# Where the mLSTM gates' scans, maxima and exponentials stand among the tiles of the second pooling half

### What is the reference?

```python
a_pool, z_pool, q, k, v, o, z_m, i_pre, f_pre, g_pool, g_mlstm = split_projection(proj)
y_pool = multiscale_pool(pool_buf, a_pool, ...) * silu(z_pool)   # window means, per-group linear map, scale
ig = i_pre + gb[:N_HEADS]
lf = log_sigmoid(f_pre + gb[N_HEADS:])
# per chunk of the mLSTM, with the running maximum m:
b = cumsum(lf)
m_t = maximum(b + m, max(b_t - b_s + ig_s))
w_state = exp(b_last - b + ig - m_new)
decay = exp(b_last + m - m_new)
h = num / maximum(abs(den), exp(-m_t))
```

### What does the change do?

On ScalarE, `gate_logs` and `gate_exps` are cut into single functions, and these stand ahead of tiles 1, 2, 7, 8 and 9 instead of 1 and 5. On VectorE, `gate_scans`, `gate_maxima` and `gate_columns` are cut in the same way, and the pieces stand ahead of tiles 3, 4, 5, 6, 7, 8, 9, 11 and 13. On TensorE, `decays` moves from tile 9 to 10 and `columns` from 9 to 12. The instructions are the same; `mnew` of the samples is computed earlier.

```diff
 # TensorE
             for t in range(18):
                 if t < 17:
                     tokens("a", 1, t)
-                if t == 9:
+                if t == 10:
                     decays()
                 if t > 0:
                     pool_step(1, t - 1)
-                if t == 9:
+                if t == 12:
                     columns()
 # ScalarE
         def gate_logs():
             e.wait_ge(act_pj, pj_read(("gate", 3)))
             e.activation(out=lfR[:, :], in_=lfR[:, :], func=AF.Exp).then_inc(act_ef, 1)
+
+        def gate_logs_2():
             e.wait_ge(act_ef, 1)
             e.activation(out=lfR[:, :], in_=lfR[:, :], func=AF.Ln, bias=1.0, scale=1.0).then_inc(act_lf, 1)
 
-        def gate_exps():
+        def gate_exp_decays():
             e.wait_ge(dve_dec, 1)
             e.activation(out=dec[:, :], in_=dec[:, :], func=AF.Exp).then_inc(act_dec, 1)
+
+        def gate_exp_weights():
             e.wait_ge(dve_w, 1)
             e.activation(out=G3[0:4, :], in_=igR[:, :], func=AF.Exp, bias=LNK, scale=1.0).then_inc(act_w, 1)
+
+        def gate_exp_thresholds():
             e.wait_ge(dve_thr, 1)
             e.activation(out=G3[32:36, :], in_=lfR[:, :], func=AF.Exp, bias=math.log(EPS), scale=2.0).then_inc(act_thr, 1)
...
             for t in range(18):
                 if t == 1:
                     gate_logs()
-                if t == 5:
-                    gate_exps()
+                if t == 2:
+                    gate_logs_2()
+                if t == 7:
+                    gate_exp_decays()
+                if t == 8:
+                    gate_exp_weights()
+                if t == 9:
+                    gate_exp_thresholds()
                 if t < 17:
                     pool_a(1, t)
 # VectorE
             e.tensor_tensor_scan(out=nbR[:, :], data0=rmR[:, :], data1=lfR[:, :], initial=0.0, op0=ALU.mult, op1=ALU.add).then_inc(*own.up())
+
+        def gate_lasts():
             e.wait_ge(own.sem, own.n)
             e.tensor_tensor(out=igR[:, :], in0=igR[:, :], in1=nbR[:, :], op=ALU.add).then_inc(*own.up())
...
+
+        def gate_tops():
             e.wait_ge(own.sem, own.n)
             e.tensor_reduce(out=gm[:, 1:17], in_=by_chunk(igR), axis=AX.X, op=ALU.max).then_inc(*own.up())
...
             e.tensor_tensor(out=dec[:, :], in0=mprev[:, :], in1=mx[:, :], op=ALU.subtract).then_inc(dve_dec, 1)
+            e.tensor_tensor(out=mnew[:, 17:33], in0=mx[:, 17:33], in1=nbl[:, 17:33], op=ALU.subtract).then_inc(dve_mnew, 1)
+
+        def gate_weights():
             e.tensor_tensor(out=by_chunk(igR), in0=by_chunk(igR), in1=mx[:, 1:17].unsqueeze(2).to_broadcast([4, 16, 128]), op=ALU.subtract).then_inc(*own.up())
...
+
+        def gate_thresholds():
             e.tensor_tensor(out=by_chunk(lfR), in0=by_chunk(nbR), in1=mx[:, 1:17].unsqueeze(2).to_broadcast([4, 16, 128]), op=ALU.subtract).then_inc(*own.up())
...
-        def gate_columns():
+        def gate_spread():
             e.wait_ge(pe_decb, 1)
             e.tensor_copy(out=decb[:, :], in_=ST[:, 0:132]).then_inc(dve_decb, 1)
+
+        def gate_columns():
             e.wait_ge(pe_wcol, 1)
             e.tensor_copy(out=wcol[:, :], in_=ST[:, 256:392]).then_inc(dve_wcol, 1)
...
             for t in range(1, 18):
                 if t == 3:
                     gate_scans()
+                if t == 4:
+                    gate_lasts()
                 if t == 5:
+                    gate_tops()
+                if t == 6:
                     gate_maxima()
+                if t == 7:
+                    gate_weights()
                 if t == 8:
+                    gate_thresholds()
+                if t == 9:
                     gate_decays()
                 pool_out(1, t - 1)
-                if t == 9:
+                if t == 11:
+                    gate_spread()
+                if t == 13:
                     gate_columns()
```

More of the change, by code:

```diff
@@ L1219, in gate_maxima @@
             e.tensor_tensor(out=by_meta(lfR), in0=by_meta(nbR), in1=mx[:, 0:1].to_broadcast([4, 16]), op=ALU.subtract).then_inc(dve_thr, 1)
-            e.tensor_tensor(out=mnew[:, 17:33], in0=mx[:, 17:33], in1=nbl[:, 17:33], op=ALU.subtract).then_inc(dve_mnew, 1)
         def gate_decays():
```

### What does the profiler show before the change?

One profiled execution on the slowest core, in us unless ns is written; L12 is line 12 of the kernel. 1 busy time (PEld: TensorE's weight loads), 2 busy tenths in 40 slices (PEclk: granted clock), 3 DMA queues, 4 the chain that ended last, 5 costly groups with the idle time before them and its releaser, 6 DMA issues.

```text
span 1545.4 us, 27835 instructions; the slowest of 8 cores (1521.8 to 1545.4 us)
## 1 busy us (share of the span) xinstructions
PE 1403.4 (91%) x8234; PEld 654.8 (42%) x8392; DVE 747.3 (48%) x1472; ACT 665.8 (43%) x1283; POOL 411.2 (27%) x390
## 2 busy tenths in 40 slices
PE   4788698999998999998999998999966999799997
PEld 2444354444443444444444443444422445344453
DVE  2342523756674765574576564575650222124335
ACT  3544313655564555555565554555540111012112
POOL 3110001434443433352343352343340000000001
PEclk9899789999999999999999999999987999899998
DMA  9696024676889966699877799776698226724416
GB/s 181 154 188 100 16 75 95 154 169 164 197 176 207 220 169 170 166 194 222 200 174 169 173 200 205 177 195 172 166 200 198 83 85 142 179 82 165 159 42 204
DMA packets 135995, 246.90 MB, mean 160 GB/s; under 512 B 9099, under 2 KB 48907, under 8 KB 135834
## 3 DMA queue, kind: packets, MB, share of 16 engines
q1 hardware_dynamic: 95758, 205.70, 50.0%
q0 software_dynamic: 40096, 39.41, 17.9%
HBM read 191.11 MB, written 94.11 MB: 185 GB/s over the span
## 4 chain that ended last, share of the span: by engine, by line
PE 76%; DMA 12%; issue 4%; DVE 4%; ACT 2%; POOL 1%; SPq 1%; DVEq 0%; ACTq 0%; POOLq 0%
PE PJ L568 28%; PE PJ L584 6%; DMA ring<-w_in 6%; PE CU L628 3%; PE NUM L692 3%; PE CU L871 3%; PE PJ L871 3%; PE CU L636 2%; PE PJ L844 2%; PE NUM L844 2%; PE CU L844 2%; PE SN L871 2%; PE CU L796 1%; DMA yspE<-yTE 1%; PE ST L673 1%
## 5 line engine op out<-in xcount | busy, mean ns | idle before, releaser
L568 PE MATMUL PJ<-ring,hnT 128*128 128x512 bf16 x2216 | 519.0, 381 | 14.8 <-DMA ring<-w_in 12.7
L568 PEld LDWEIGHTS PJ<-ring,hnT 128*128 128x128 bf16 x2256 | 217.5, 98 | 261.4 <-issue 21.0
L1272 DVE SCALAR_TENSOR_TENSOR Css<-Css,decb,CU 128x512 f32<-128x512 f32 x256 | 179.9, 744 | 125.9 <-PE CU L636 122.3
L1262 DVE SCALAR_TENSOR_TENSOR Cst<-Cst,decb,CU 128x512 f32<-128x512 f32 x256 | 179.8, 744 | 114.5 <-remote 96.1
L1518 POOL TENSOR_SCALAR to<-to 128x512 f32<-128x512 f32 x64 | 95.5, 1493 | 341.2 <-ACT to L955 341.2
L1018 ACT ACTIVATE Cbf<-Cst,decb 128x512 bf16<-128x512 f32 x256 | 170.3, 714 | 14.3 <-DVE Cst L1260 11.7
L1063 ACT ACTIVATE GR<-zs,sm 128x512 f32<-128x512 f32 x64 | 46.2, 722 | 234.6 <-POOL sm L1525 234.6
L1501 POOL CAST Csb<-Css 128x2048 bf16<-128x2048 f32 x64 | 120.7, 1886 | 10.6 <-DMA Css<-sC 10.6
L584 PE MATMUL PJ<-hnT,ring 128*128 128x512 bf16 x500 | 112.8, 383 | 9.0 <-ACT qT L955 8.4
L1521 POOL TENSOR_TENSOR zs<-to,zs 128x512 f32<-128x512 f32 x64 | 81.4, 1272 | 42.4 <-ACT zs L955 42.1
L1492 POOL TENSOR_SCALAR rs<-ss 128x1 f32<-128x1 f32 (+1 forms) x34 | 6.6, 193 | 288.3 <-ACT sqy L1138 203.3
(11 more groups left out here) (298 smaller groups left out, 2017.0 us busy)
## 6 DMA issues: line engine op xcount, KB each, us to landing
Css<-sC SPq DMA_DIRECT2D x64, 1024.0 KB, 10.6
C_s<-Css SPq DMA_DIRECT2D x64, 1024.0 KB, 8.0
ring<-w_in POOLq DMA_DIRECT2D x28, 1024.0 KB, 20.6
yTs<-ysp SPq DMA_DIRECT2D x32, 512.0 KB, 6.7
xt<-xp SPq DMA_DIRECT2D x16, 512.0 KB, 7.4
ysp<-yTb SPq DMA_DIRECT2D x16, 512.0 KB, 2.8
ypS<-ypsp SPq DMA_DIRECT2D x32, 256.0 KB, 3.9
xr<-xp SPq DMA_DIRECT2D x16, 512.0 KB, 5.2
```

The source lines that it names most:

```text
L568: ins = e.matmul(out=b[:, :], lhsT=hnT[:, kc, c0:c1], rhs=w[:, kc, :], start=(kc == 0), stop=(kc == 7))
L1262: e.scalar_tensor_tensor(out=cst[:, dc, :], in0=cst[:, dc, :], scalar=decb[:, 4 * c + h:4 * c + h + 1], in1=CU[n % 2][:, :], op0=ALU.mult, ...
L1272: e.scalar_tensor_tensor(out=cst[:, r, :], in0=cst[:, r, :], scalar=decb[:, dcol:dcol + 1], in1=CU[n % 2][:, :], op0=ALU.mult, op1=ALU.add ...
```

### How long did it take before?

| | |
|---|---|
| time, median of 3 runs | 1544.14 us (1535.96 to 1570.65) |
| span of the profiled execution, slowest core | 1545.4 us |
| spans of the 8 cores | 1521.8 to 1545.4 us |
| TensorE busy | 1403.4 us (91%) |
| VectorE busy | 747.3 us (48%) |
| ScalarE busy | 665.8 us (43%) |
| GpSimd busy | 411.2 us (27%) |
| granted TensorE clock, mean of the core | 0.966 |
| chain that ended last, TensorE's share | 76% |
| TensorE busy from 139 to 225 us | 66.08 of 86.00 us |
| granted clock from 139 to 225 us | 0.82 |

### What was predicted before the run?

TensorE was taken to set the second pooling half's pace if VectorE and ScalarE empty its banks in time. 12 us gained, 2 to 3 us back roughly paid by clock, net 11 us: 1533 us, range 1521 to 1546.

### What happened to the run time?

The kernel now needs 1.0% less time.

The changed kernel takes 1525.26 us (median of 6 runs, 1522.66 to 1530.2), the kernel before 1538.7 us over its 6 runs (1535.61 to 1570.65). The ratio is 0.9897 with a 95% interval of 0.9863 to 0.993, that is 1.03% faster, about 15.8 us (1538.7 x 0.0103), with an interval of 10.8 to 21.1 us. The two medians lie 13.4 us apart, which is inside it. 1533 us were predicted. In some executions, here and in the experiments, the cores of one die or of both show a lower granted clock and take longer, so traces are read on cores that don't show it.

What follows compares the result with a forecast made beforehand.

Steps and rivals of the forecast that it cites:

- The 8.6 us wait goes: Second pooling half, tile 5: ScalarE's copy to `abf` no longer stands behind the three exponentials, so TensorE's 8.6 us wait should go.
- VectorE's cast of tile 4 comes at about 162 us, most of the 3.2 us wait for `pooled` stays.: Tile 4 on VectorE: cast still behind scan, sum, maxima and three casts, at about 162 us; most of 3.2 us stays.
- Between exponential and logarithm one copy gets through, worth about 2 of the 3.7 us at tile 1.: ScalarE's two functions over `lfR`: one copy passes between them, saving about 2 of TensorE's 3.7 us wait for `abf`.
- The later place of the column products spares the 1.5 us wait for `decb`.: Column products on TensorE: placed later, they should spare their wait for `decb`, some 1.5 us.
- A second pair of table loads and new waits around tiles 7 to 9 take 2 to 3 us back.: ScalarE's table loads, 1.3 us each, and 2.3 us pieces meeting 2.2 us tiles at tiles 7 to 9: 2 to 3 us back.
- Roughly paid by a higher clock after a shorter pause.: TensorE's clock in the second pooling half: a shorter pause keeps it higher, roughly paying the 2 to 3 us taken back.
- TensorE is busy through what follows, so the gain reaches the end.: After the second pooling half: TensorE is busy through nearly all that follows, so the net 11 us should reach the end.
- The opposite case, 1550 us: Table loads and waits hold copies of tiles 7 to 9, each piece stops TensorE, heads absorb the rest: about 1550 us.

### Why was the prediction right, and where a step missed?

The kernel went from 1538.7 to 1525.3 us; the ratio of the times makes it 1.03% faster, about 15.8 us, and the medians lie 13.4 us apart. The main cause is that the gate work no longer keeps TensorE waiting in the second pooling half: that half shrank from 113.5 to 98.8 us, with 11.8 us less idle TensorE and 3.8 us less time lost at a lower clock. The prediction said 11 us and 1533 us from the same cause. The measured time lies inside its range of 1521 to 1546 us, and 7.7 us below 1533. Of these, 5.4 us are the starting value: 11 us were taken from 1544.14 us, the median of three runs, where six runs give 1538.7. The rest is the net of the sum, which was too small. By its own terms the sum comes to 12 and not 11 us, as the 2 to 3 us that it took back were to be paid by the clock.

- **"The 8.6 us wait goes"** (TensorE's longest, for ScalarE's copy `abf` of tile 5). Right. It is absent from the trace after. It had two causes one behind the other: with ScalarE's exponentials moved from tile 5 to 7 alone, the half was only 1.0 us shorter (112.5 us), as a wait of 6.0 us for `ypb` behind VectorE's block of maxima and subtractions appeared. With VectorE's block moved from tile 5 to 6 as well, still nothing laid out singly, it was 6.0 us shorter (107.5 us). That is the largest single part of the gain, and it comes from place, behind the sixteen products that follow tile 4, and not from cutting.
- **"VectorE's cast of tile 4 comes at about 162 us, most of the 3.2 us wait for `pooled` stays."** The cast came at 162.14 us, but that the number agrees is luck: the prediction was read from a core whose half begins at 131.9 us, and the half of the core measured begins at 134.8 us. Counted from the start of the half, 30 us were predicted and 27.3 us measured (median of the cores), because the scan starts 16.5 us in and not 18, and from its start to the cast pass 10.9 us and not 12. The wait of 3.2 us became 2.5 + 2.3 us, so it grew by 1.6 us on the slowest cores instead of shrinking a little. In kernels that both have exponential and logarithm together, the first product over 512 columns starts 31.2 us into the half with the scans in one block and 30.9 us with them laid out, so cutting them brought some 0.4 us if anything.
- **"Between exponential and logarithm one copy gets through, worth about 2 of the 3.7 us at tile 1."** The wait fell to 1.4 us, by 2.3 us. With exponential and logarithm put back together, the half took only 1.4 us more, as part of what the first wait loses the later wait for `pooled` gives back. The mechanism was right and the size a little high.
- **"The later place of the column products spares the 1.5 us wait for `decb`."** The wait is gone. With the column products put back at tile 9 the half took 2.5 us more, with waits of 1.5 us for `decb` and 1.1 us for `DM`; the second isn't in the kernel before, and comes from the decays being computed a tile later in the changed one.
- **"A second pair of table loads and new waits around tiles 7 to 9 take 2 to 3 us back."** This is the step that failed. Both loads are in the trace, 1.28 us each, and TensorE waits for nothing over 0.3 us there. The three exponentials stand between copies to `abf`, so that the copies are at most 3.4 us apart, which the banks in hand cover. With the three together ahead of tile 7, and VectorE's pieces together ahead of tile 6, TensorE waited 3.9 us and the half took 4.7 us more; with VectorE's together alone it took 98.9 us, no more than changed (ScalarE's together alone was not run). So cutting ScalarE's block is worth 4.7 us against that place in one block, and the prediction had priced the pieces as if part of that wait stayed.
- **"Roughly paid by a higher clock after a shorter pause."** The clock gave 3.8 us (9.2 to 5.4 us lost), and as there was nothing to pay for, it came on top. Before, TensorE did almost nothing for some 12 us, from 160 to 172 us; the granted clock was 0.50, the lower level of 1.2 GHz, from 165 to 175 us, and 0.69 from 175 to 180 us.
- **"TensorE is busy through what follows, so the gain reaches the end."** It did, as far as the times tell: 14.7 us in the half, and 10.8 to 21.1 us by the interval of the ratio. In the profiled executions the part behind the half took 1293.1 us before and 1286.3 us after (medians of the cores). It also took 1282.0 us with exponential and logarithm together and 1292.8 us with the column products at tile 9, so this difference isn't put down to the change.
- **The opposite case, 1550 us**, needed each piece to stop TensorE and the heads to absorb the rest. Neither happened: no piece at tiles 7 to 9 stopped it for more than 0.3 us, and the part behind the half didn't get longer.

On the table loads, the Trainium skill, page "ScalarE: Activation LUTs", section "What ACT_TABLE_LOAD costs", gives about 1.28 us for the load and about 1.38 us more for a drain at every switch to a different set. The trace has the first and not the second: from the end of the copy before (177.35 us) to the start of the exponential (178.66 us) pass 1.31 us, load included. Here the measurement decides, and this switch cost ScalarE 1.3 us. On the clock, the Trainium skill's page "TensorE: Matmul & The Clock Gate", section "What's actually happening", has idleness lower it and activity release it; the 0.50 behind the long pause of the kernel before agrees.

### What carries over to other kernels?

When a wait names one engine, look at how long the other one that feeds the same stage was away: moving only the named one brought 1.0 us here, moving both 6.0 us. Side work on an engine whose result is needed about one tile later (ScalarE's copy to `abf`) is best cut into pieces shorter than the banks in hand last: 6.8 us away from the copies cost 4.7 us here, gaps of up to 3.4 us cost no wait that the trace shows. Side work on an engine whose result is needed several banks later (VectorE's casts within tiles 5 to 8) could stay in one block, of some 6 us here, provided that it doesn't stand in front of a group that needs its result at once. The table loads between the pieces made no wait either, as ScalarE had time to spare there; no run takes them out alone.

### What did the runs show of the hardware?

The column products are 34 matmuls of 36 x 8 in float32. TensorE counts as busy all through them, and yet the granted clock falls while they run, in the kernel before and in the changed one. Before, with 1.00 in the stretch ahead of it (TensorE's and the other engines' busy time, then the clock, as above):

```profile
205.00:210.00 5.00, 5.00 (x27) 5.00 (x26) 0.00 (x0) 0.00 (x0) 0.00 (x0) 0.54 0.08 26
210.00:215.00 5.00, 4.67 (x19) 2.48 (x20) 1.32 (x6) 0.60 (x1) 0.00 (x0) 0.50 0.34 61
```

And after:

```profile
200.00:205.00 5.00, 4.67 (x32) 4.04 (x33) 0.12 (x1) 0.00 (x0) 0.00 (x0) 0.77 0.00 0
205.00:210.00 5.00, 5.00 (x28) 2.39 (x27) 0.98 (x2) 1.19 (x2) 0.00 (x0) 0.89 0.00 0
```

So busy time alone doesn't tell the clock. With both blocks whole in the changed kernel, the clock fell later still. These are the stretch of the column products on core 2, and the one behind it:

```profile
198.42:202.38 3.96, 3.96 (x36) 3.94 (x36) 0.69 (x1) 0.32 (x1) 0.00 (x0) 1.00 0.00 0
202.38:206.40 4.02, 3.87 (x17) 2.01 (x19) 0.09 (x1) 0.60 (x1) 0.00 (x0) 0.58 0.00 0
```

There the 34 matmuls took 3.96 us, at full clock to their end. The same 34 matmuls took 5.8 to 6.9 us on the cores of the kernel before, 4.1 to 5.2 us after, and 4.1 to 4.8 us in the changed kernel with the columns back at tile 9; with ScalarE's exponentials moved alone, in a half otherwise as before, they took 4.6 to 5.5 us. How long they take follows how early in them the clock falls, and neither their place nor the wait of 1.5 us ahead of them explains that. What does stays open.
